# A decoder block's expert stage: the block weights of a slot written by one VectorE operation instead of 17 ScalarE operations

## The edit

ScalarE's copy of the 16 weight columns and its 16 scaled copies of `place` are gone, with the tile `wT` and its semaphore. VectorE does one multiply with a 128x512 output instead: the weights read straight from PSUM, each repeated over 32 columns, times `place`, repeated over 4 groups. It stands in VectorE's list after the dot of tick 3, and waits there for the weight transpose. The queries, which share the PSUM bank and waited for ScalarE's copy, now wait for this write.

```diff
--- before.py
+++ after.py
@@ -432,7 +432,7 @@
     q_sb, sc, sc2 = mem.take(2, P), mem.take(2, P), mem.take(2, P)
     key_val, key_idx = mem.take(2, 16), mem.take(2, 16)
     key_num = mem.take(2, 16).bitcast(U32)
-    by_row, wT = mem.take(8, 16), mem.take(16)
+    by_row = mem.take(8, 16)
     by_row_w = mem.take(8, 16)
     block = mem.take(2, 16, 32)
     in_eight, of_eight, my_eight = mem.take(8), mem.take(16), mem.take(8)
@@ -522,7 +522,7 @@
     best_neg, exp_kept, tanh_kept = sem("best_negated"), sem("exp_kept"), sem("tanh_kept")
     q_out, q_kept, s_out, s_kept = sem("query_out"), sem("query_kept"), sem("key_score_out"), sem("key_score_kept")
     idxT_out, idxT_kept = sem("idxT_out"), sem("idxT_kept")
-    wT_out, wT_kept, block_set = sem("wT_out"), sem("wT_kept"), sem("block_set")
+    wT_out, block_set = sem("wT_out"), sem("block_set")
     out_done = sem("out_done")
     Fin_a = Steps(sem("final_act_step"), ["copy", "square", "root"])
     Fin_d = Steps(sem("final_dve_step"), ["eps", "rstd", "out"])
@@ -988,7 +988,7 @@
                     if n:
                         pe.wait_ge(idxT_kept, n)
                     if n > 2:
-                        pe.wait_ge(wT_kept, n - 2)
+                        pe.wait_ge(block_set, n - 2)
                 pe.wait_ge(wq_in[s], 16 * n + 16)
                 for c in range(DC):
                     mm = pe.matmul(ps[:, 4, s * P:(s + 1) * P], wq[:, s, c, :], h2T[:, c, :],
@@ -1300,22 +1300,6 @@
                 G.await_(act, "arg", n)
                 f(z2[:, par, :], z2[:, par, :], ACT.Tanh, scale=GELU_B).then_inc(tanh_kept, 1)
 
-            def keep_weights(n):
-                act.wait_ge(wT_out, n + 1)
-                if n:
-                    act.wait_ge(block_set, n)
-                copy(wT, ps[:, 4, 16:32]).then_inc(wT_kept, 1)
-
-            def blocks(n, part):
-
-                act.wait_ge(wT_kept, n + 1)
-                if n > 1:
-                    act.wait_ge(v_used, 16 * (n - 1))
-                for g in range(8 * part, 8 * part + 8):
-                    b = f(block[:, n % 2, g, :], place[:, g % 4, :], ACT.Copy, scale=wT[:, g:g + 1])
-                if part == 1:
-                    b.then_inc(block_set, 1)
-
             def finish(t, part):
                 if part == 0:
                     Fin_a.k = 0
@@ -1345,10 +1329,6 @@
                         tanh(n - 1)
                     if tick == 3 and n > NH and n % NH == 1:
                         finish(n // NH - 1, 0)
-                    if tick in (3, 4) and 1 <= n <= N:
-                        if tick == 3:
-                            keep_weights(n - 1)
-                        blocks(n - 1, tick - 3)
                     if tick == 5 and n + 2 < N:
                         keep_queries(n + 2)
                     if tick == 6 and n + 2 < N:
@@ -1687,6 +1667,15 @@
                         dve.wait_ge(wT_out, n)
                     G.done(tt(by_row_w, over(wt[:, par, :], 8), spread(in_eight, 16), mul), "by_row")
 
+            def blocks(n):
+
+                dve.wait_ge(wT_out, n + 1)
+                if n > 1:
+                    dve.wait_ge(v_used, 16 * (n - 1))
+                tt(block[:, n % 2, :, :].rearrange("p (a q) b -> p a q b", q=4),
+                   ps[:, 4, 16:32].rearrange("p (a q) -> p a q", q=4).unsqueeze(3).to_broadcast([P, 4, 4, 32]),
+                   place.unsqueeze(1).to_broadcast([P, 4, 4, 32]), mul).then_inc(block_set, 1)
+
             def finish(t, part):
                 if part == 0:
                     Fin_d.k = 0
@@ -1714,6 +1703,8 @@
                         dot(n, tick)
                     if tick < 3 and 1 <= n <= N:
                         gelu(n - 1, tick)
+                    if tick == 3 and 1 <= n <= N:
+                        blocks(n - 1)
                     if tick == 1 and 2 <= n + 1 < N:
                         keep_rows(n + 1)
                     if tick in (5, 9) and n > NH and n % NH == 1:
```

## The computation

```python
# h: (512, 1024); u, v: (16384, 1024); 8 heads, 16 experts per head and token
q = (h @ w_q).reshape(b, t_len, H, 2, 128)
s = jnp.einsum('bthcd,hckd->bthck', q, sub_keys)
s_top, i_top = lax.top_k(s, 16)
cand = (s_top[..., 0, :, None] + s_top[..., 1, None, :]).reshape(b, t_len, H, 256)
best, j = lax.top_k(cand, 16)
i1 = jnp.take_along_axis(i_top[..., 0, :], j // 16, axis=-1)
i2 = jnp.take_along_axis(i_top[..., 1, :], j % 16, axis=-1)
experts, gates = i1 * 128 + i2, jax.nn.softmax(best, axis=-1)
# per token: 128 experts
act = jax.nn.gelu(jnp.einsum('cd,ckd->ck', x, u[experts]))
y = jnp.einsum('ck,ckd->cd', act * gates, v[experts])
```

## Baseline

| | before |
|---|---|
| median of 3 runs | 1908.53 us (1902.93 to 1911.73) |
| the profiled execution, its own time | 1904.25 us |
| its span in the profile | 1902.5 us |
| TensorE busy | 1292.1 us (68%) |
| VectorE busy | 1138.1 us (60%) |
| ScalarE busy | 483.4 us (25%) |
| GpSimd busy | 987.7 us (52%) |
| mean DMA rate over the span | 330 GB/s |
| mean granted TensorE clock | 0.782 of full speed |

### Its profile

How to read it: one execution, slowest core, us unless ns; L and a number is a source line. 1 busy time by engine, 2 the same in 40 slices (tenths; PEclk the granted TensorE clock), 3 DMA queues, 4 the chain that set the end, 5 groups by cost and what they waited for, 6 DMA issues and landing times.

```text
span 1902.5 us, 21191 instructions
## 1 busy us (share of the span) xinstructions
PE 1292.1 (68%) x6966; PEld 738.8 (39%) x6966; DVE 1138.1 (60%) x3128; ACT 483.4 (25%) x1516; POOL 987.7 (52%) x1075
## 2 busy tenths in 40 slices
PE   7999878668589758757876588578773344443333
PEld 4545467434366324435642244357531112221000
DVE  3022242387786568768667677687676666666641
ACT  1100541134421234342122254421221112111001
POOL 3000000145665566666665666666666666667763
PEclk9999578858799867778888788788777777667557
DMA  6343101489998999999999999999999999999996
GB/s 212 103 111 89 59 1 77 148 299 339 385 380 339 411 375 409 409 362 394 409 386 408 409 409 409 369 388 403 385 409 409 409 409 404 409 409 410 406 405 231
DMA packets 176652, 627.14 MB, mean 330 GB/s; under 512 B 19744, under 2 KB 28960, under 8 KB 175136
## 3 DMA queue, kind: packets, MB, share of 16 engines
q0 software_dynamic: 147456, 536.94, 72.0%
q1 hardware_dynamic: 27632, 84.97, 12.3%
q10 hardware_dynamic: 1456, 3.88, 0.6%
HBM read 616.80 MB, written 6.82 MB: 328 GB/s over the span
## 4 chain that ended last, share of the span: by engine, by line
DMA 21%; PE 19%; DVE 16%; POOL 12%; issue 7%; ACT 2%; POOLq 0%; ACTq 0%; DVEq 0%
DMA sb<-in_peer_v,sb 16%; DVE sb L1660 7%; PE ps L1037 7%; POOL sb L629 6%; POOL sb L618 6%; DMA sb<-in_peer_u,sb 4%; PE ps L994 3%; PE ps L749 2%; DVE sb L1423 1%; PE ps L657 1%; PE ps L686 1%; DVE sb L1428 1%; PE ps L741 1%; PE ps L882 1%; PE ps L881 1%
## 5 line engine op out<-in xcount | busy, mean ns | idle before, releaser
L618 POOL DMA_INDIRECT sb<-in_peer_u,sb x512 | 485.5, 948 | 543.5 <-DVE sb L1645 350.1
L1660 DVE CUSTOM_DVE_ANT_0 sb<-sb,ps 128x1024 f32<-128x1024 f32 x512 | 619.8, 1215 | 167.3 <-DMA sb<-in_peer_u,sb 165.6
L629 POOL DMA_INDIRECT sb<-in_peer_v,sb x512 | 486.5, 950 | 351.7 <-PE ps L1037 211.4
L1037 PE MATMUL ps<-sb 128*32 128x512 f32 x2048 | 355.3, 827 | 379.1 <-DMA sb<-in_peer_v,sb 378.9
L1037 PEld LDWEIGHTS ps<-sb 128*32 128x32 f32 x2048 | 73.3, 135 | 564.7 <-issue 561.7
L994 PE MATMUL ps<-sb 128*128 128x128 f32 x1024 | 154.4, 318 | 23.0 <-ACT sb L1307 21.9
L994 PEld LDWEIGHTS ps<-sb 128*128 128x128 f32 x1024 | 147.0, 230 | 31.5 <-issue 31.2
L403 PE MATMUL ps<-sb 128*128 128x512 f32 x352 | 152.1, 592 | 0.8 <-DVE sb L271 0.8
L749 PE MATMUL ps<-sb 128*128 128x128 f32 (+1 forms) x960 | 129.3, 295 | 4.1 <-DVE sb L1428 2.4
L749 PEld LDWEIGHTS ps<-sb 128*128 128x128 f32 x960 | 122.3, 208 | 17.0 <-issue 7.5
L1315 ACT ACTIVATE sb<-sb 128x32 f32<-128x32 f32 x512 | 112.5, 307 | 1.0
(11 more groups left out here) (242 smaller groups left out, 1580.6 us busy)
## 6 DMA issues: line engine op xcount, KB each, us to landing
sb<-in_wq_sk SPq DMA_DIRECT2D x64, 576.0 KB, 9.3
sb<-in_w_out SPq DMA_DIRECT2D x8, 2048.0 KB, 12.1
sb<-in_w_ch SPq DMA_DIRECT2D x22, 512.0 KB, 4.0
sb<-in_peer_u,sb POOLq DMA_INDIRECT x512, 9.1
sb<-in_peer_v,sb POOLq DMA_INDIRECT x512, 8.9
sb<-in_x SPq DMA_DIRECT2D x8, 512.0 KB, 6.6
mixed_rows<-sb SPq DMA_DIRECT2D x14, 256.0 KB, 4.4
sb<-mixed_rows SPq DMA_DIRECT2D x4, 896.0 KB, 7.2
```

The lines of the kernel that those rows point to most:

```text
L618: pool.indirect_dma_start(u_ring[:, s, :], None, K.peer_u, bass.IndirectOffsetOnAxis(ap=idx[:, n % 4, j:j + 1], axis=0)).then_inc(u_in[s], 16)
L629: pool.indirect_dma_start(v_ring[:, s, :], None, K.peer_v, bass.IndirectOffsetOnAxis(ap=idxT[:, n % 4, g:g + 1], axis=0)).then_inc(v_in[s] ...
L1037: mm = pe.matmul(ps[32 * j:32 * j + 32, half, :], block[:, n % 2, 4 * j + q, :], v_ring[:, p % RING, half * 512:(half + 1) * 512], start=F ...
L1660: ttr(out=u_ring[:, s, :], in0=u_ring[:, s, :], in1=flat(ps[:, 2:4, :]), scale=1.0, scalar=0.0, op0=mul, op1=add, accum_out=z[:, n % 2, j: ...
```

## Expected

The prediction took the row gathers to bind the expert stage, where the change acts. It summed 1908.5 us + 4 for later queries - 2 at tile ends to 1911 us, 8 in 10 between 1896 and 1930 us.

## On the chip

Change in run time: +0.71%.

The change made the kernel slower by 0.7%: median 1922.89 us (1913.55 to 1931.12, 15 runs) against 1908.62 us (1898.04 to 1916.44, 15 runs) before, a ratio of 1.0071 with a 95% interval of 1.0048 to 1.0095. The time lies inside the forecast range of 1896 to 1930 us and 12 us above the forecast of 1911 us. The loss is small, but clear of the noise, where the forecast was "no real change". The granted clock does not explain it: over the executions its mean was 0.771 to 0.780 for the changed kernel and, over 31 executions, 0.761 to 0.785 for the kernel before. The profiled execution took 1914.91 us, with a span of 1913.2 us.

A forecast was written before the change was run, and what follows sets the result against it.

The forecast's parts named there:

- 4 us lost and 2 us won back: Whole kernel: +4 us from later query matmuls, -2 us at three tile ends, added to 1908.5 us.
- The row gathers bind where the change acts: Expert stage: row gathers bind, bandwidth at 409 or 410 GB/s for long stretches, shortfall some 38 us.
- 117 us of ScalarE work go, and nothing waits for them: ScalarE: 16 scalings and one copy removed, 3.65 us a slot over 32 slots, with no engine seen waiting for them.
- 32 writes of 0.685 us are added to VectorE: VectorE: 32 operations of 128x512 with PSUM as a source, 22 us of work in all.
- VectorE will stand 4.0 us at the transpose in the slot shown, and this is absorbed: VectorE after the third-tick dot: held-back dots done by about 1574.6, before 1579.36, where it waited 5.75 us anyway.
- The forecast's strongest way to be slower: VectorE's 4.7 us a slot returns u buffers late, holding v gathers; 1 us a slot lost gives about 1940 us.
- The queries start 0.54 us a slot later, 16 us in all, and a quarter of it is counted: 4 us: TensorE's query matmuls, 30 slots: wait for a 0.69 us write replaces a 0.15 us copy; gathers bind, so a quarter counts.
- 2 us come back at the three tile ends: Three tile ends inside the expert stage: copy no longer behind ScalarE's finish, up to 2 us each, 2 us counted in all.

## Afterwards

### Why the forecast range held and the forecast time was 12 us too low

The forecast was 1911 us with a range of 1896 to 1930 us. The range was wide enough for the 1922.89 us that came. The sum behind it, 4 us lost and 2 us won back, was not right: 14.3 us were lost.

**The main cause.** The change made the next queries wait for VectorE. Before, ScalarE, mostly idle, copied the 16 transposed weight columns as soon as they were there, and that released the query matmuls, which share the PSUM bank. After, the release is a VectorE write that stands in VectorE's list behind mixer steps and a dot. TensorE's idle time before the queries went from 23.0 to 44.6 us, and the kernel took 1922.89 us for 1908.62. With only this wait added to the old kernel, the queries behind the same dot and no work moved, it took 1920.01 us for 1908.93, ratio 1.0061 of the change's 1.0071. With ScalarE's small copy put back as the release, and the large write left on VectorE, the ratio was 0.9992.

**The row gathers bind where the change acts.** Right for the slots without mixer work, where the rate stayed at 409 GB/s. It was read as one statement for the whole stage, and there it misled. In the slots that the mixer's recurrence shares, TensorE and VectorE hand results to each other, and GpSimd stops issuing gathers meanwhile. In one such slot it issued nothing for 12.3 us before, and for 3.0 and 13.9 us after, and the bandwidth fell to 89 GB/s before and 67 GB/s after for some us. There the chain of waits between the two engines sets when buffers are freed, and so when gathers start, and a delay in it is paid. This is read from one slot; that the price arises in such slots more than in others was not tested by a run.

**117 us of ScalarE work go, and nothing waits for them.** No run took away this work alone. With the 16 scalings off ScalarE, the copy kept, and the write on VectorE at tick 3, the time did not change (ratio 0.9992, interval 0.9967 to 1.0018).

**32 writes of 0.685 us are added to VectorE.** Right: 0.688 us each, 22.0 us in all. With ScalarE's copy put back as the release, and its scalings gone in exchange for the writes, they cost nothing that can be measured (ratio 0.9992).

**VectorE will stand 4.0 us at the transpose in the slot shown, and this is absorbed.** Right, in size and in effect. In a slot without mixer work it stood 4.27 us, then ran three dots back to back, and was again waiting for key scores, for 2.20 us instead of 5.75. Over all slots it stood 64.0 us. The same wait added alone to the old kernel gave a ratio of 1.0009 (0.9986 to 1.0032), and the idle time before the dots stayed, 164.8 us for 167.3: the engine stood for the transpose instead of for rows. The forecast's strongest way to be slower, about 1940 us by late `u` buffers, went through this wait and did not come.

**The queries start 0.54 us a slot later, 16 us in all, and a quarter of it is counted: 4 us.** This is the step that failed. That the queries would wait longer was named, and both of its sizes were off. The delay was taken as the difference of two durations, 0.69 us of write for 0.15 us of copy, from a slot where VectorE stood ready. In such slots it was right: TensorE's idle time before the queries went from 0.46 to 0.98 or 0.99 us a slot. In the recurrence slots VectorE was not ready: in the one shown, the transposed weights were there at 583.80 and the write began at 587.46, behind two mixer steps of 0.69 us with waits in them and a dot of 1.21 us. The wait grew by 21.6 us in all, not 16, and 18.9 us of that fell in the 20 of the 29 slots that have mixer work beside them. And the price was not a quarter: with only the queries' wait added, 15.4 us more idle time (38.4 for 23.0) went with 11.1 us of kernel time (1920.01 less 1908.93), near 0.7 us for each; in the change 21.6 us went with 14.3 us. These are ratios of one profile's idle time and medians, so they are rough. At the price that the added wait alone gave, 21.6 us are worth some 15 us instead of 4, an estimate near the 14.3 us that the change cost.

The reason for the price is in the order behind the queries. The Trainium skill says of the engines (PSUM — Partial Sum Buffer, section Engine vs sequencer instructions) that the queues of ScalarE, VectorE and GpSimd are strict FIFO and that TensorE's matmuls start in program order. The trace agrees: in the recurrence slot TensorE stood 2.73 us before the queries, the mixer's matmuls came after them, and VectorE, whose next mixer step needed these, stood 3.28 us in turn. The stretch from the transpose to a later mixer step of that slot took 21.50 us for 17.05. Of the 4.45 us more, 2.9 us lie between the transpose and the start of the queries. Another 1.5 us lie in the row of small mixer matmuls behind the queries, which took 7.3 us (593.84 to 601.11) instead of 5.8 (580.58 to 586.36), since its second half ran at 0.69 us each instead of 0.43. The granted clock was 1.00 of full speed from 588 to 597 us and 0.54 from 597 to 602, the lower of the two levels (1.2 GHz) for most of that time. Before the change the clock fell too, but only behind this row: it was 1.00 from 580.5 to 586.4 us and 0.51 from 586.4 to 588.

**2 us come back at the three tile ends, where the copy stood behind ScalarE's finish of the tile.** Seen in the waits, not measured in time by itself. TensorE's idle time before the queries fell at the three tile ends from 2.1, 2.3 and 2.3 us to 1.0 us each, 3.7 us in all. The 21.6 us above are what is left after this.

**What would have helped.** With the same write placed right behind the step that makes the weights, the kernel took 1897.81 us for 1905.93, ratio 0.9960, though VectorE then stood 108.4 us for the transpose. Placed ahead of the dot of tick 3, but behind the mixer work of tick 2, the ratio was 1.0019. So the operation was not what cost, but its place in an in-order list. Why the write behind the weights is faster than the kernel before by 0.4%, and not only equal, stays open: its wait before the queries is 14.2 us, below the 23.0 us with ScalarE's copy, but no run told this apart from ScalarE's freed time. At 0.7 us of kernel time for each, the 8.8 us less would be worth about 6 of the 8.1 us, an estimate.

### What to carry to other kernels

When work moves to another engine, ask first which waits its last instruction releases, and where in the new engine's list it will stand; the release comes when that engine gets there, not when the input is ready. Keep a release that another engine waits for on whichever engine is free at that moment, or place it directly behind the step that makes its input: here a standing engine with 108.4 us of idle time gave the fastest kernel. And read the delay in the kind of slot where the new engine is busiest, not in the clearest one, since a stage that is bound by transfers on average can hold slots in which a chain between two engines sets the pace.

### What the runs showed of the hardware

One VectorE multiply with a 128x512 float32 output and both inputs repeated by a step of zero took 0.688 to 0.692 us on average with the weights in PSUM (three kernels) and 0.689 and 0.692 us with them in SBUF (two kernels). So the source made no difference here. The 16 ScalarE operations of 128x32 with the same total output took 3.50 us.
